# Start of a decoder layer: order of the first loads, banks of the first key projection, and identity products around input tiles 4 to 6

### What is the reference?

```python
xn = rms_norm(x, norm_mix_g[l])
z  = xn @ w_in
q, k, v, g, gu, gv, a_ret, a_gm = jnp.split(z, SPLIT_IDX, axis=-1)
q = rotary(q.reshape(B, T, RET_HEADS, RET_DK), pos)
k = rotary(k.reshape(B, T, RET_HEADS, RET_DK), pos) * (RET_DK ** -0.5)
v = v.reshape(B, T, RET_HEADS, RET_DV).astype(jnp.float32)
o, new_state = retention(q, k, v, ret_state0.astype(jnp.float32))
...
```

### What does the change do?

- GpSimd no longer waits for tile 1 before it asks for the query weights.
- Tiles 1 and 3 are asked for by ScalarE's queue, ahead of its first square. SyncE asks for tile 0, identity, constants, gains and tile 2; after the query weights for the cosines; after the value weights for tiles 4 to 8, and then for the mask d16 (before: tiles 4 to 6 and d16 after the query weights, 7 and 8 after the value weights, cosines ahead of both).
- The first key projection (block 0, head 0) goes to banks 4 and 5 and has no wait for the rotary products of the queries.
- In the first chunk four groups of 16 identity products are put around the transposes of tiles 4, 5 and 6, into bank 0, behind a wait until the sample values have been copied out of it.

```diff
+    def qk_bank(m, kk):
+
+        return 4 if (m, kk) == (0, 1) else 0
+
...
-            if due(rot_p, 2 * m + kk):
-                eng.wait_ge(rot_p, 2 * m + kk)
+            if m > 0:
+                if due(rot_p, 2 * m + kk):
+                    eng.wait_ge(rot_p, 2 * m + kk)
...
-                    ins = eng.matmul(PS[:, u, 0:e - a], w[:, kc, kk * 256 + u * 128:kk * 256 + (u + 1) * 128], XT[:, kc, a:e],
+                    ins = eng.matmul(PS[:, qk_bank(m, kk) + u, 0:e - a], w[:, kc, kk * 256 + u * 128:kk * 256 + (u + 1) * 128], XT[:, kc, a:e],
...
-        def warm(k):
+        def warm(k, bank=5):
             for _ in range(k):
-                eng.matmul(PS[:, 5, 0:128], ident[:], ident[:], start=True, stop=True)
+                eng.matmul(PS[:, bank, 0:128], ident[:], ident[:], start=True, stop=True)
...
             if n == 0:
                 if due(scm_ok, 1):
                     eng.wait_ge(scm_ok, 1)
+                if due(vs_ev, 1):
+                    eng.wait_ge(vs_ev, 1)
+                warm(16, 0)
                 xn_t(4, 7)
+                warm(16, 0)
                 xn_t(5, 3)
+                warm(16, 0)
                 if due(xt_ev, 5):
                     eng.wait_ge(xt_ev, 5)
                 xn_t(6, 7)
+                warm(16, 0)
...
+        for i in (1, 3):
+            eng.dma_start(out=XB[i], in_=xp[(i - 1) * 128:i * 128, :]).then_inc(d_x[i], 16)
         x_square(0)
         x_square(1)
...
-            TT(out=rc[:, :, 0:w], in0=PS[:, 0:2, 0:w], in1=cosb, op=ALU.mult)
-            TT(out=rs[:, :, 0:w], in0=PS[:, 0:2, 0:w], in1=sinb, op=ALU.mult).then_inc(rot_p, 1)
+            src = PS[:, qk_bank(m, kk):qk_bank(m, kk) + 2, 0:w]
+            TT(out=rc[:, :, 0:w], in0=src, in1=cosb, op=ALU.mult)
+            TT(out=rs[:, :, 0:w], in0=src, in1=sinb, op=ALU.mult).then_inc(rot_p, 1)
...
-        if due(d_x[1], 16):
-            eng.wait_ge(d_x[1], 16)
         load_q(0)
         load_v(0)
         load_g(0)
...
         x_load(0)
-        x_load(1)
         eng.dma_start(out=ident[:], in_=c_ident[:, :]).then_inc(d_cst, 16)
         eng.dma_start(out=cst[:], in_=c_cst[:, :]).then_inc(d_cst, 16)
         eng.dma_start(out=gmix, in_=g_mix[:, :]).then_inc(d_gmix, 16)
-        for i in range(2, 4):
-            x_load(i)
-        cs_load(0)
+        x_load(2)
         iq, vq = SLOT["qk", 0]
         if due(d_w[iq], vq):
             eng.wait_ge(d_w[iq], vq)
-        for i in range(4, 7):
-            x_load(i)
-        eng.dma_start(out=d16[:], in_=c_d16[:, :]).then_inc(d_d16, 16)
+        cs_load(0)
         iv, vv = SLOT["v", 0]
         if due(d_w[iv], vv):
             eng.wait_ge(d_w[iv], vv)
-        for i in range(7, NXB):
+        for i in range(4, NXB):
             x_load(i)
+        eng.dma_start(out=d16[:], in_=c_d16[:, :]).then_inc(d_d16, 16)
```

### What did one profiled run look like?

The page is one execution under the profiler, slowest core; times in us unless marked ns, Lnnn a source line. Parts: engine busy times, 40 slices in busy tenths (PEclk is TensorE's granted clock), DMA queues, the critical chain, the costliest instruction groups (busy, mean ns, idle before and its releaser), DMA issues.

```text
span 1497.0 us, 23737 instructions; the slowest of 8 cores (1493.1 to 1497.0 us)
## 1 busy us (share of the span) xinstructions
PE 1456.5 (97%) x8140; PEld 740.6 (49%) x8140; DVE 706.0 (47%) x854; ACT 523.9 (35%) x921; POOL 215.9 (14%) x439
## 2 busy tenths in 40 slices
PE   6899999999999999999999999999999999999997
PEld 5344444444444445555555555455544555455543
DVE  2576667767666751111366744463233222322256
ACT  3666465465565461111444311253100111011122
POOL 1322122122222120000233200111000000000011
PEclk9999999999999999999999999999999999999999
DMA  9798579779968967050310443443252133030013
GB/s 195 178 253 210 178 179 219 177 192 211 228 177 190 223 188 128 1 85 1 59 29 1 82 62 57 85 141 57 33 82 37 20 57 49 9 56 1 1 73 155
DMA packets 132693, 163.07 MB, mean 109 GB/s; under 512 B 39200, under 2 KB 90784, under 8 KB 132576
## 3 DMA queue, kind: packets, MB, share of 16 engines
q1 hardware_dynamic: 85248, 114.89, 26.9%
q0 software_dynamic: 47328, 46.66, 22.1%
HBM read 155.63 MB, written 44.17 MB: 133 GB/s over the span
## 4 chain that ended last, share of the span: by engine, by line
PE 88%; DVE 4%; ACT 3%; issue 3%; POOL 1%; DMA 0%; DVEq 0%; ACTq 0%; SPq 0%; POOLq 0%
PE PS L314 12%; PE PS L713 11%; PE PS L698 10%; PE PS L702 10%; PE PS L386 7%; PE PS L307 7%; PE PS L654 4%; PE PS L617 4%; PE PS L608 4%; PE PS L374 4%; PE PS L561 3%; PE PS L575 3%; PE PS L480 2%; PE PS L474 1%; DVE MT L1044 1%
## 5 line engine op out<-in xcount | busy, mean ns | idle before, releaser
L314 PE MATMUL PS<-W,XT 128*128 128x512 bf16 (+1 forms) x1088 | 257.7, 380 | 1.4 <-ACT TM L752 1.0
L985 ACT ACTIVATE TM<-PS 128x384 f32<-128x384 f32 (+2 forms) x110 | 56.8, 516 | 346.1 <-PE PS L698 284.6
L1309 DVE TENSOR_TENSOR MT<-PS,TM 128x384 bf16<-128x384 f32 (+2 forms) x110 | 64.6, 587 | 239.0 <-PE PS L702 235.5
L698 PE MATMUL PS<-XT,W 128*128 128x384 bf16 (+2 forms) x880 | 171.5, 338 | 0.3 <-ACT XT L973 0.3
L702 PE MATMUL PS<-XT,W 128*128 128x384 bf16 (+2 forms) x880 | 171.5, 338 | 0.0
L713 PE MATMUL PS<-W,MT 128*128 128x512 bf16 (+1 forms) x748 | 162.3, 379 | 0.0
L314 PEld LDWEIGHTS PS<-W,XT 128*128 128x128 bf16 (+1 forms) x1088 | 99.8, 97 | 116.3 <-issue 9.2
L307 PE MATMUL PS<-XT,W 128*128 128x384 bf16 (+2 forms) x640 | 121.5, 344 | 3.5 <-DVE MT L1045 2.1
L702 PEld LDWEIGHTS PS<-XT,W 128*128 128x128 bf16 x880 | 86.1, 98 | 67.5
L698 PEld LDWEIGHTS PS<-XT,W 128*128 128x128 bf16 x880 | 85.9, 98 | 67.5 <-issue 0.7
L386 PE MATMUL PS<-GT,W 128*128 128x384 bf16 (+2 forms) x640 | 118.2, 338 | 0.0
(11 more groups left out here) (125 smaller groups left out, 1880.2 us busy)
## 6 DMA issues: line engine op xcount, KB each, us to landing
MT<-st_in SPq DMA_DIRECT2D x64, 512.0 KB, 5.5
rss<-MT SPq DMA_DIRECT2D x64, 512.0 KB, 4.1
W<-w_in POOLq DMA_DIRECT2D x16, 1024.0 KB, 13.7
W<-w_ffn_in POOLq DMA_DIRECT2D x10, 1024.0 KB, 13.7
GT<-xp SPq DMA_DIRECT2D x16, 512.0 KB, 9.4
TM<-xp SPq DMA_DIRECT2D x16, 512.0 KB, 3.5
yp<-TM SPq DMA_DIRECT2D x16, 512.0 KB, 2.7
TM<-cs SPq DMA_DIRECT2D x12, 384.0 KB, 4.9
```

What stands on the lines that cost most here:

```text
L314: ins = eng.matmul(PS[0:e - a, bank, :], XT[:, kc, a:e], w[:, kc, :], start=(kc == 0), stop=(kc == 7))
L698: ins = eng.matmul(PS[:, pr[0], 0:e - a], w[:, kc, (fl % 4) * 128:(fl % 4 + 1) * 128], XT[:, kc, a:e], start=(kc == 0), stop=(kc == 7))
L1309: TT(out=MT[:, un[2], a:e], in0=PS[:, pr[1], 0:e - a], in1=SL[gi % 3][:, 0:e - a], op=ALU.mult).then_inc(f_done, 1)
```

### How fast was the old version?

| | |
|---|---|
| median of 3 runs | 1498.41 us (1498.12 to 1498.73) |
| the profiled execution's own time | 1498.54 us |
| its span, slowest core | 1497.0 us (cores 1493.1 to 1497.0) |
| PE busy | 1456.5 us, 97% |
| DVE busy | 706.0 us, 47% |
| ACT busy | 523.9 us, 35% |
| POOL busy | 215.9 us, 14% |
| granted TensorE clock, mean of the slowest core | 0.993 |
| chain that ended last | PE 88%, DVE 4%, ACT 3%, issue 3%, POOL 1% |
| HBM | 133 GB/s over the span |

### What was expected?

TensorE, busy 97%, was taken as the bound, with only its first 55 us open to gain: -1.5 + 0.8 - 1.7 = -2.4 us, with part of the lead -2.9, giving 1495.5 us, range 1492.6 to 1499.0.

### What happened to the run time?

The kernel needs nearly the same time, 0.17% more.

The changed kernel took 1500.77 us (median) against 1498.46 us for the kernel before in the same rounds: ratio 1.0017, 95% interval 1.0010 to 1.0024. That is 2.3 us slower; 2.9 us faster was forecast. The eight cores' spans in the two profiles agree: their median went from 1494.15 to 1497.45 us.

What follows compares the result with a forecast made beforehand.

Steps and rivals of the forecast that it cites:

- tile 6 "1.5 us sooner": First chunk: ScalarE's square of tile 6, at 37.97 us behind its DMA, was estimated to come 1.5 us sooner.
- 4.5 us of earlier query weights: Start of the kernel: the query weights start 4.5 us earlier, on DMA engines nearly full from 5 us on.
- way to the other side: At the start: gains and input tiles land 3 us later beside the weights, clock stays low, 1501.6 us; slower 0.10.
- nearly full from 5 us on: Start of the kernel: the DMA engines the earlier query weights use were taken as nearly full from 5 us on.
- +1 us on that chain: Input chain, started by the norm gains at 10.43 us: the query weights as a rival load cost +1 us.
- key projection's lead of 3.8 us: First key projection: 2.14 us of idle gone and up to 1.7 us from clock, counting only as tiles land sooner.
- 1.7 us of lower clock: First key projection: its 16 matmuls took 4.55 us against 2.87 for equal ones, so up to 1.7 us more.
- good part: First key projection: a good part of its lead may add to the -2.4 us sum, making -2.9 us.
- charge of 0.8 us: First chunk: four groups of identity products at 0.94 us each, half falling into waits, charged 0.8 us.
- forecast 1.7: Second block's first projection: identity products lift the clock, 4.37 us becoming about 2.7, so 1.7 us back.

### Why was the prediction wrong?

**Main cause.** The change asks for input tiles 4 to 6 only when the value weights have landed, instead of when the query weights have, on DMA engines that are full: in the median core the request moved from 23.6 to 28.6 us, ScalarE's square of tile 6 from 36.3 to 40.3 us, and the end of the second block's query projection from 49.9 to 52.6 us. The kernel is 2.3 us slower (ratio 1.0017, 1.0010 to 1.0024). With the loads of the change alone the kernel was slower too (1.0013, 1.0004 to 1.0023), with TensorE's part alone it was not (0.9992, 0.9983 to 1.0002), and with the old order of SyncE's loads put back and all else changed it took the old time again (0.9996, 0.9986 to 1.0005). That last run moves the cosines and the mask back too; that the tiles count is read from ScalarE's waits, which are for the tiles (12.44 us before the square of tile 4 on the slowest core).

**The step that failed: tile 6 "1.5 us sooner".** It came 4.1 us later in the median core. The prediction saw that the lead counts only as far as tiles 4 to 6 land sooner, and that they would now be asked for behind the value weights. It then let 4.5 us of earlier query weights outweigh this, without placing the new request in time. A row of the kernel before had what was needed: there SyncE asked for tiles 7 and 8, which stood behind the value weights, at 34.12 us, and for tiles 4 to 6 at 24.39. Even if the value weights landed 4.5 us sooner, the tiles would be asked for at 29.6 us, 5.2 us later than before; measured were 30.40 us on the slowest core and 5.0 us later in the median core. And behind the value weights GpSimd had already asked for the gate weights, which no one needed before the first gate projection at 54.67 us; with these held back until tile 6 was squared, tile 6 came at 36.0 us instead of 40.3. The sign of this one term turned the sum: with +4.1 for -1.5 it is +4.1 + 0.8 - 1.7 = +3.2 us, beside 2.7 at the stage's end and 2.3 in the time. The prediction's way to the other side gave a time near the measured one (1501.6 us), partly by luck: it had the tiles late beside the early weights and not behind the value weights, and the clock low, which it was not, and gave slower times a chance of 0.10.

**The early query weights.** They did land sooner: SyncE's next request, which waits for them, came at 19.3 instead of 23.6 us in the median core, and that behind the value weights at 28.6 instead of 32.7. But the query projection that reads them began 2.1 us later (26.6 instead of 24.5), because the input chain was late. That the DMA engines were nearly full from 5 us on before the change holds for seven of the eight cores (busy share 0.81 to 1.02 from 5 to 10 us) and less for the one that the prediction read (0.65). In the changed kernel the share was 0.98 to 1.04 on all eight: asking sooner found little room.

**The gains, "+1 us on that chain".** Too small, and not in the sum: VectorE's first scaling started at 13.0 instead of 10.4 us, +2.6. It was not the main cause: with GpSimd's wait for tile 1 put back it started at 11.0, and the kernel still took 1.0012 (1.0003 to 1.0021) of the time before, because the tiles were as late as ever. The Trainium skill, "DMA: Bandwidth & Descriptors", section "Issuing engines are not separate DMA queues" and its rules for kernel authors, says that transfers issued from SyncE, ScalarE and GpSimd run on the same 16 DMA engines and interleave, so that spreading them gives no bandwidth. The trace agrees: with tiles 1 and 3 on ScalarE's queue and the weights early, the constants and the gains came later (TensorE's first identity products, which wait for the constants, began at 9.1 instead of 6.6 us in the median core).

**The cosines.** The prediction did not look at them. Asked for only at 19.9 us, they held the first rotary product until 31.7 us on the slowest core; its input, the first half of a run of 32 matmuls from 27.3 to 32.9 us, was there at about 30.1. That took the key projection's lead from VectorE: the rotary products of the keys began at 34.87 us, against 34.30 on the slowest core before, although the key projection had ended 1.3 us sooner. The tiles came later still.

**The key projection's lead of 3.8 us.** Right as a mechanism, and rightly not counted in full. The gap of 2.14 us is gone and both projections ran at full clock, 5.58 us for 32 matmuls. The 1.7 us of lower clock, though, stood on four of the eight cores only; on the other four the key projection had taken 2.87 us before the change too. With the loads as before, it ended at 30.5 us in the median core instead of 33.3, and then TensorE waited for the value weights, 3.43 us on one core, and ScalarE for the tiles: nothing of the lead reached the second block, whose projection ended at 49.8 against 49.9 us. The "good part" that was to add 0.5 us to the gain was not seen.

**The identity products.** The mechanism held, and the sizes were nearly right. The charge of 0.8 us does not follow from its own working: four groups of 0.94 us are 3.8 us, and half of that in waits leaves 1.9. What they cost was 0.7 us (6.7 instead of 6.0 us from the prepared keys to the projection, with and without them at full clock), so over four fifths fell into waits. They give 1.5 us of the forecast 1.7 in the median core: the projection took 2.76 us on all eight cores, where before three cores had that and the other five 4.2 to 5.1. Both together shortened the stretch from the prepared keys to the projection's end from 10.5 to 9.5 us, where the prediction had 0.9 us. The granted clock of the changed kernel's slowest core was 0.83 from 40 to 50 us, a mix of the two levels 1.2 and 2.4 GHz, and 1.00 from 50 to 60. The Trainium skill, "TensorE: Matmul & The Clock Gate", section "Part 1: The HAM clock gate", describes half rate, 1.2 GHz, as the default that activity releases; these rows agree, since products whose result nobody reads were enough.

### What carries over to other kernels?

Where the DMA engines are full, an earlier request for one load is paid for by another (here the query weights landed 4.3 us sooner, and the first scaling, which waits for the gains, started 2.6 us later): write down the loads in the order in which their first users stand, and put each request there, behind nothing that is needed later. When a request moves behind another load, read in the old trace when that load landed: this is where the request now starts. Holding a load back is no better without its own deadline: asked for 10 us ahead of their use, the gate weights took 16 us to land, and the kernel was 8 us slower than before the change. Before counting a lead on one engine, find every load on which the next joint instruction hangs; here the value weights and tile 6 both stood there, and ScalarE's program order tied them together.

### What did the runs show of the hardware that was not expected?

- A small load can be late with no weights beside it. The 80 KB of constants, issued at 2.44 us before and at 1.98 in the changed kernel, were there at 6.6 us before and at 9.1 after (first identity product, median core). With GpSimd's wait put back and the query weights asked for at 6.0 us it was still 9.2, so the early weights do not explain it. What else had moved by then were tiles 1 and 3, 512 KB each, now asked for by ScalarE at 1.06 us; that they are the cause is not shown, as no run moved them back alone. The first scaling, which waits for the gains, is another case: there the early weights made 2.0 of the 2.6 us.
- The cores differ by several microseconds in when the same load lands (tile 6 squared between 33.9 and 41.8 us over the cores of one profile, that of the changed kernel with SyncE's old order), so the mechanism of a change of 2 us at the start is read from medians over the cores and not from one core, although the time is that of the slowest.
- Casting loads hold the DMA engines longer. The changed kernel's slowest core, 24 to 50 us in 40 slices (full share nearly throughout, GB/s counted in bytes that land):

```profile
GB/s 179 211 187 150 166 174 165 165 151 186 195 150 184 199 306 180 195 312 298 307 339 331 307 325 331 207 269 346 283 268 299 360 315 243 219 228 314 369 381 287
```

About 170 GB/s while mostly weights and cosines are in flight (24 to 30 us), about 200 while tiles and gate weights share the engines (30 to 35 us), about 300 afterwards with tiles and states. Core 0 of the changed kernel, from 28 to 46 us, gives the same by queues: 4.16 MB of plain loads took 74.2% of the engines and 0.77 MB of converted weights 27.9%. By my estimate from these numbers a megabyte of converted weights, counted as it lands, costs the engines about twice what a megabyte of input tiles does. That makes the megabytes of weights in front of tile 6 weigh more than their size says.
